# Hybrid convolution, S5 and mixture-of-experts layer: gathers issued two blocks ahead, a last stage without GpSimd, and the last blocks drained one by one

### Which function is being tuned?

```python
h2 = modulate(rms_norm(x, g_ffn), shift2, scale2)
# ... each token picks 6 of 64 experts; its rows are sorted by expert and padded to whole blocks
def expert_block(args):
    tok, wt, e = args
    xb = h[tok]                                      # gather
    yb = (silu(xb @ w1[e]) * (xb @ w3[e])) @ w2[e]   # 1024 -> 2 x 256 -> 1024
    return yb * wt[:, None]
routed = zeros_like(h).at[tok_buf].add(ys)           # scatter-add
ffn = swiglu(h2, ws1, ws3, ws2) + routed
x = x + gate2 * ffn
out = rms_norm(x, g_final)
```

### Which lines change?

In step i GpSimd now issues the gather of block i+2, and then the adding DMA of block i-2. It waits for the token numbers of block i+2 and for the transposes of block i, whose buffer is reused. In the drain TensorE runs the w2 product of the last block but one before it turns the last block's hidden rows, and the last product writes another pair of PSUM banks, so that it waits for no copy. In the last stage the odd sums are loaded once the odd adding DMAs have landed and the even sums once the even ones have; VectorE does all the adding, first a pass over the odd sums, then one over the even sums, and GpSimd nothing. A small square root is run ahead on ScalarE.

```diff
@@ gpsimd
+            gp.wait_ge(s_slot, 3)
+            gp.wait_ge(s_xgt, 1)
+            gather(0)
...
             def pair(j):
                 for i, b, ticks in ((2 * j + 1, 1, 4 * j - 1), (2 * j + 2, 0, 4 * j + 1)):
                     first = isinstance(i, int) and i == 1
-                    reached(gp, s_slot, i + 2)
-                    reached(gp, s_xgt, i)
+                    reached(gp, s_slot, i + 3)
+                    reached(gp, s_xgt, i + 1)
                     settled(0 if first else ticks)
-                    gather(1 - b)
+                    gather(b)
...
-            p.memset(pwt[:, 0, 0:1], 0.0).then_inc(s_fin, 1)
-
-            for i in range(NT):
-                gp.wait_ge(s_x[i], 64)
-                tt(ffn[:, i], ffn[:, i], ffn1[:, i], ALU.add).then_inc(s_both, 1)
@@ sync
-            q.wait_ge(s_fin, 1)
+            n_blocks = q.value_load(nblk[0:1, 0:1], min_val=NE, max_val=MAX_BLOCKS)
+            q.wait_ge(s_sc[1], 16 * (n_blocks // 2))
             for i in range(NT):
-                q.dma_start(ffn[:, i], ffn_v[0][:, i]).then_inc(s_x[i], 16)
                 q.dma_start(ffn1[:, i], ffn_v[1][:, i]).then_inc(s_x[i], 16)
+            q.wait_ge(s_sc[0], 16 * (n_blocks // 2) + 16)
+            for n, tiles in enumerate(EVEN):
+                q.dma_start(ffn[:, tiles], ffn_v[0][:, tiles]).then_inc(s_even[n], 16)
@@ scalar
             act.wait_ge(s_e2, last)
-            act.wait_ge(s_sc[0], 16 * (n_blocks // 2))
+            act.wait_ge(s_sc[1], 16 * (n_less_2 // 2))
             rows_out(1)
             act.wait_ge(s_e2, last + 1)
-            rows_out(0)
+            act.wait_ge(s_sc[0], 16 * (n_blocks // 2))
+            rows_out(0, bank=4)
+            a.activation(rs[:, 0, 0:1], eps[:], ACT.Sqrt).then_inc(s_rms, 1)
@@ tensor
             pe.wait_ge(s_ehe, last)
+            product2(e, 1)
             pe.wait_ge(s_eh, last + 1)
             hidden_turn(0)
-            product2(e, 1)
             pe.wait_ge(s_ehe, last + 1)
-            pe.wait_ge(s_ey, last)
-            product2(e_last, 0)
+            product2(e_last, 0, bank=4)
@@ vector
-            dve.wait_ge(s_ey, last)
+            dve.wait_ge(s_sc[1], 16 * (n_less_2 // 2))
             pick_rows(last - 1, 1)
...
             dve.wait_ge(s_fbc, 32)
+            for i in range(NT):
+                f = ffn1[:, i]
+                dve.wait_ge(s_x[i], 48)
+                step(tt(f, f, gate2[:], ALU.mult))
+                step.run(tt(x1[:, i], x1[:, i], f, ALU.add))
+            step.settle()
             for i in range(NT + 1):
                 if i < NT:
                     f = ffn[:, i]
-                    dve.wait_ge(s_both, i + 1)
+                    dve.wait_ge(s_even[min(i, 2 + i // 4)], 32)
                     step(tt(f, f, gate2[:], ALU.mult))
```

More of the change, by code:

```diff
@@ L87, in layer_kernel @@
     PER_M = 4
+    EVEN = (slice(0, 1), slice(1, 2), slice(2, 4), slice(4, 8))
     assert (PAIRS - 2) % RUN == 0 and NT == 8 and KC == 8 and D_SSM == 2 * P and S == 64 and FK == 2
@@ L252, in layer_kernel @@
         held_w = [small(f"held_w{b}", 1) for b in range(2)]
-        nblk = small("nblk", 1, I32)
+        nblk = small("nblk", 2, I32)
         eblk = small("eblk", 2)
@@ L286, in layer_kernel @@
         s_x = [sem(f"tile_loaded{i}") for i in range(NT)]
-        s_ada0 = [sem(f"w_ada_first{n}") for n in range(4)]
+        s_ada0 = [sem(f"w_ada_first_then_even_sums{n}") for n in range(4)]
         s_row0 = sem("first_rows")
@@ L404, in layer_kernel @@
         s_sc = [sem(f"rows_scattered{b}") for b in range(2)]
-        s_fin = sem("experts_summed")
+        s_even = s_ada0
         s_fbc = sem("final_rows_loaded")
@@ L409, in layer_kernel @@
         s_res = sem("result_ready")
-        s_both = sem("both_sums_added")
         s_out = sem("result_stored")
@@ L831, in _ @@
             n_blocks = act.value_load(nblk[0:1, 0:1], min_val=NE, max_val=MAX_BLOCKS)
+            n_less_2 = act.value_load(nblk[0:1, 1:2], min_val=NE - 2, max_val=MAX_BLOCKS - 2)
             def turned_high(i, b):
@@ L838, in turned_high, with rows_out @@
                                  ps[:, 4 + kq, :].rearrange("p (k c) -> p k c", k=4), ACT.Copy).then_inc(s_xgA, 1)
-            def rows_out(b):
-                a.activation(yo[b][:].rearrange("c (n f) -> c n f", n=2), ps[:, 6:8, :], ACT.Copy).then_inc(s_ey, 1)
+            def rows_out(b, bank=6):
+                a.activation(yo[b][:].rearrange("c (n f) -> c n f", n=2), ps[:, bank:bank + 2, :], ACT.Copy)\
+                 .then_inc(s_ey, 1)
             def silu(b):
@@ L1219, in hidden_turn, with product2 @@
                 mm.then_inc(s_eht, 1)
-            def product2(e, b):
+            def product2(e, b, bank=6):
                 w = w2t[:].rearrange("p q k n -> p (q k) n")
@@ L1225, in product2 @@
                     for k in range(FK):
-                        mm = t.matmul(ps[:, 6 + n, :], hidT[b][:, k, :],
+                        mm = t.matmul(ps[:, bank + n, :], hidT[b][:, k, :],
                                       w[:, bass.ds(third(e) * FK + k, 1), n * 512:(n + 1) * 512],
@@ L1624, in r_blocks @@
                 step(v.tensor_reduce(eblk[:, 0:1], rsm[:, NB, :], AX.X, ALU.add))
-                step(v.tensor_copy(nblk[:], rsm[:, PE_, NE - 1:NE]))
+                step.run(v.tensor_copy(nblk[:, 0:1], rsm[:, PE_, NE - 1:NE]))
+                step(ts(nblk[:, 1:2], rsm[:, PE_, NE - 1:NE], -2.0, None, ALU.add))
                 step(v.tensor_copy(ends[:], rsm[0:1, PE_, :]))
@@ L1716, in _ @@
             n_blocks = dve.value_load(nblk[0:1, 0:1], min_val=NE, max_val=MAX_BLOCKS)
+            n_less_2 = dve.value_load(nblk[0:1, 1:2], min_val=NE - 2, max_val=MAX_BLOCKS - 2)
             def hidden(b):
@@ L1756, in _ @@
                 if i:
-                    dve.wait_ge(s_rms, 2 * NT + i)
+                    dve.wait_ge(s_rms, 2 * NT + 1 + i)
                     step(v.reciprocal(rs[:, 4, one(i - 1)], rs[:, 4, one(i - 1)]))
@@ L1916, in _ @@
             gp.wait_ge(s_sc[1], 16 * (n_blocks // 2))
+            gp.wait_ge(s_xg[0], 16 * (n_blocks // 2) + 32)
             gp.wait_ge(s_xg[1], 16 * (n_blocks // 2) + 16)
             settled(2 * last + 1)
-            p.memset(pwt[:, 0, 0:1], 0.0).then_inc(s_fin, 1)
-            for i in range(NT):
-                gp.wait_ge(s_x[i], 64)
-                tt(ffn[:, i], ffn[:, i], ffn1[:, i], ALU.add).then_inc(s_both, 1)
 INPUTS = ["x", "c", "w_ada", "b_ada", "g_mix", "w_in", "conv_w", "conv_b", "g_conv", "lam_re", "lam_im", "log_dt",
```

### Where does the old version spend its time?

How to read it: one execution, slowest core, us unless ns; L and a number is a source line. 1 busy time by engine, 2 the same in 40 slices (tenths; PEclk the granted TensorE clock), 3 DMA queues, 4 the chain that set the end, 5 groups by cost and what they waited for, 6 DMA issues and landing times.

```text
span 1702.1 us, 24886 instructions
## 1 busy us (share of the span) xinstructions
PE 1509.5 (89%) x5962; PEld 942.0 (55%) x5964; DVE 950.4 (56%) x1880; ACT 595.1 (35%) x886; POOL 479.8 (28%) x504
## 2 busy tenths in 40 slices
PE   6898999999899998888999988989999998999930
PEld 3555454454444446666666666756676666766620
DVE  4454555313333547565775756565565556677719
ACT  5101000112211115444554544444444445456512
POOL 0980000000000002342433333332333333334334
PEclk9898999999999998999999999999999999999975
DMA  9612334302302517797898897777777779799854
GB/s 311 172 41 96 97 112 141 107 0 111 142 38 111 199 60 298 234 323 251 282 332 263 278 311 269 206 251 246 211 231 272 242 251 308 232 346 327 253 155 189
DMA packets 115860, 353.10 MB, mean 207 GB/s; under 512 B 22825, under 2 KB 59626, under 8 KB 90866
## 3 DMA queue, kind: packets, MB, share of 16 engines
q1 hardware_dynamic: 90058, 279.30, 43.5%
q0 software_dynamic: 24048, 68.71, 18.4%
q10 hardware_dynamic: 1720, 4.67, 0.7%
HBM read 309.68 MB, written 61.36 MB: 218 GB/s over the span
## 4 chain that ended last, share of the span: by engine, by line
PE 59%; DMA 21%; issue 8%; DVE 5%; POOL 3%; ACT 2%; SPq 1%; ACTq 0%; DVEq 0%; POOLq 0%
DMA xg<-h_d,slot_id 20%; PE ps L998 14%; PE ps L1226 10%; PE ps L1075 6%; PE ps L1210 4%; PE ps L1212 4%; PE ps L1211 4%; PE ps L1198 4%; PE ps L1154 2%; POOL ffn_d L1868 2%; PE ps L957 2%; PE ps L914 2%; PE ps L1175 1%; DVE x L1755 1%; PE ps L1125 1%
## 5 line engine op out<-in xcount | busy, mean ns | idle before, releaser
L1226 PE MATMUL ps<-w2t,hidT 128*128 x664 | 330.0, 643 | 1.5 <-ACT yo L841 1.5
L1706 DVE TENSOR_TENSOR w_parts<-w_raw,w_parts (+1 forms) x256 | 296.5, 1220 | 45.7 <-ACT w_parts L807 39.9
L1210 PE MATMUL ps<-w_parts,xgh 128*128 (+1 forms) x664 | 294.4, 443 | 5.4 <-DVE xgl L1697 5.4
L1888 POOL TENSOR_TENSOR pwt<-pwt 128x1 f32<-128x1 f32 x165 | 129.4, 784 | 589.6 <-ACT yo L841 581.8
L807 ACT ACTIVATE w_parts<-w_raw (+1 forms) x256 | 249.7, 1046 | 49.5 <-issue 45.7
L1212 PE MATMUL ps<-w_parts,xgl 128*128 (+1 forms) x664 | 262.2, 395 | 0.0
L1211 PE MATMUL ps<-w_parts,xgh 128*128 (+1 forms) x664 | 260.3, 392 | 0.0
L998 PE MATMUL ps<-hT,win 128*128 128x512 f32 x576 | 251.4, 593 | 1.5 <-ACT U L696 0.8
L1226 PEld LDWEIGHTS ps<-w2t,hidT 128*128 128x128 f32 x664 | 129.4, 206 | 136.2 <-issue 136.2
L1868 POOL DMA_INDIRECT ffn_d<-yo,row_id x83 | 178.5, 2150 | 18.4 <-issue 18.1
L998 PEld LDWEIGHTS ps<-hT,win 128*128 128x128 f32 x576 | 107.9, 190 | 132.2 <-issue 131.0
(11 more groups left out here) (319 smaller groups left out, 1529.0 us busy)
## 6 DMA issues: line engine op xcount, KB each, us to landing
w_raw<-in_w SPq DMA_DIRECT2D x128, 1024.0 KB, 9.5
w2t<-in_w SPq DMA_DIRECT2D x64, 1024.0 KB, 9.1
wada<-in_w_ada SPq DMA_DIRECT2D x16, 1024.0 KB, 5.3
win<-in_w_in SPq DMA_DIRECT2D x18, 512.0 KB, 6.1
ada<-in_w_ada SPq DMA_DIRECT2D x4, 2048.0 KB, 16.9
ffn<-ffn_d SPq DMA_DIRECT2D x16, 512.0 KB, 9.3
ffn_d<-zrow SPq DMA_DIRECT2D x10, 512.0 KB, 5.0
x_tok<-in_x SPq DMA_DIRECT2D x8, 512.0 KB, 6.4
```

The costliest lines, as they stand in the source:

```text
L1210: t.matmul(ps[:, b, :], xgh[b][:, k, :], high[:, :, k, :], start=(k == 0), stop=False)
L1226: mm = t.matmul(ps[:, 6 + n, :], hidT[b][:, k, :], w[:, bass.ds(third(e) * FK + k, 1), n * 512:(n + 1) * 512], start=(k == 0), stop=(k == ...
L1706: tt(w_parts[:, bass.ds(low, W13 // 4)], raw[:, bass.ds(low - W_LO, W13 // 4)], w_parts[:, bass.ds(high_of(e) + n * (W13 // 4), W13 // 4)] ...
L1888: tt(pwt[:, 2, 0:1], pwt[:, 3, 0:1], pwt[:, 3, 0:1], ALU.mult).then_inc(s_tick, 1)
```

### How fast was the old version?

| what | value |
|---|---|
| time, median of 3 runs | 1696.28 us (1694.67 to 1699.2) |
| the profiled execution: its own time, its span | 1703.9 us, 1702.1 us |
| TensorE busy over the span | 1509.5 us, 89% |
| first transposes of a block, no wait | start at 1592.31, next block's at 1602.65, 10.34 us |
| w2 product (8 matmuls) in that block | 3.68 us |
| w2 product in the block from 1054.62 | 5.03 us |
| 740 to 900 us: TensorE busy, granted clock, DMA share, rate | 148.17 us, 0.98, 0.88, 292 GB/s |
| 1200 to 1350 us: the same | 141.50 us, 0.97, 0.75, 242 GB/s |
| gather, adding DMA: median from issue to landing | 9.8 us, 10.0 us |
| the gathers that TensorE waited for | 29 |
| the last two adding DMAs: odd issued, even issued, both landed | 1635.80, 1640.62, 1646.76 us |
| the first pair of loaded tiles is added by GpSimd from | 1651.82 us |

### Did it help?

The kernel now needs 6.5% less time.

The kernel after takes 1587.99 us (median of 4 runs, 1584.96 to 1590.17); the kernel before, timed beside it, 1696.47 us. The ratio is 0.935, with a 95% interval of 0.9329 to 0.9371: 108.5 us less.

A forecast was written before the change was run, and what follows sets the result against it. TensorE was taken to set the pace in the block loop, with one large wait, 77.6 us for gathered rows. Sum: 1696.3 - 58 (waits) - 14 (clock) - 2 (last stage and drain) = 1622 us, range 1592 to 1662.

The forecast's parts named there:

- 58 us of waits: Block loop: three quarters of TensorE's 77.6 us wait for gathered rows goes, as DMA engines are busy 0.88 from 740 us.
- 14 us of clock: Block loop: 14 us come back from slow w2 products, out of up to 1.35 us for each of 29.
- The gather is issued too close to the use of its rows.: Block loop: gather issued behind an adding DMA, rows come 13.4 us later; median landing 9.8 us is about one block.
- It gets 16.9 us instead of 10.3.: Block loop: gather issued 3.8 us into the block has 16.9 us until its rows are needed, more than the 13.4 us.
- The place in front of the adding DMA: Block loop: the gather goes out before that block's adding DMA, where it had been behind one; no size given.
- The last stage and the drain, 2 us: After the block loop: VectorE's 51 us of passes start near 1647 and end near 1698; with the drain 2 us saved.
- The rival, that the DMA engines are the limit (1704 us): Block loop: earlier gathers push back the weights, waits grow before weight products, 1704 us; slower by over 0.3% given 0.05.

### Why the prediction named the right cause and came out too cautious

The kernel got 108.5 us faster (1696.5 to 1588.0 us), and the main cause is that TensorE no longer waits for gathered rows: 77.5 us of such waits in the block loop of the trace before, none in the trace after, and with them went 39.3 us of TensorE's busy time, which matmuls at its slower clock had cost. With the edit of GpSimd's loop alone the kernel took 1586.8 us; with the new drain and last stage alone 1697.1 us. Predicted were 1622 us, with 1592 us as the lower bound, so the measured time lies 4 us below the range. The steps that failed are two terms of the sum, the 58 us of waits and the 14 us of clock: the traces show 73.7 and 39.3 us.

- **"The gather is issued too close to the use of its rows."** Right. The lead is the time from the issue of a gather to the moment when TensorE is ready for its rows. In before it is 8.5 us at least and 10.5 us at the median, and the gathers land after 9.8 us at the median, 14.4 us at the longest; 29 of them were late. With the gather issued earlier but an adding DMA (the one by which GpSimd adds finished rows to the sum) still right in front of it, the kernel took 1584.8 us and waited for no row. Its lead was 11.4 us at least and 12.7 us at the median, its longest landing 12.1 us, and the closest gather had 0.6 us to spare. So the lead is enough without the place.
- **"It gets 16.9 us instead of 10.3."** Nearly: 15.9 us in the trace after, as GpSimd issues the gather 1.1 us after the slot numbers are there. The 10.3 us hold for no gather in particular: in before the lead runs from 8.5 to 17.8 us, and the longest wait, 5.7 us, came at a lead of 8.7 us.
- **The place in front of the adding DMA** the prediction mentioned only as a fact of the timeline. It is not idle: with the gather in front of the adding DMA but issued so late that its lead was only 9.0 us at the median, the kernel took 1617.4 us with 21.3 us of waits. So this order is good for about three quarters of the gain without more lead, as the longest landing falls from 14.4 to 10.8 us. Lead and place are two ways to the same thing, and each covers most of what the other would give; their gains do not add.
- **"I take three quarters of the wait, 58 us."** This is the first of two terms that were mis-sized: all 77.5 us went, and other waits of TensorE grew by only 3.8 us, so idle time in the loop fell by 73.7 us. The reason given was that DMA engines busy 0.88 of the time would be in the way. They did get busier, 0.96 at 327 GB/s from 740 to 900 us, and TensorE was busy for all 160 us of that stretch. What counts is whether the longest landing is inside the lead, and with 15.9 us against 10.7 us there were 5 us to spare. The longest landing could have grown by nearly half before it cost anything. Of the 3.8 us by which other waits grew, 3.2 us lie in the last block, where TensorE waits for the last expert.
- **"14 us of clock."** The second and larger miss: TensorE's busy time in the loop fell by 39.3 us with the same matmuls. The prediction looked only at the w2 product (3.68 us at the full clock, 5.03 us in the block from 1054.62). Over the loop those products gave back 22.4 us, in sixteen blocks; but the transposes ahead of them ran slow too and gave back 11.3 us (99.2 to 87.9 us). The remaining 6 us are found by subtraction, and no single line of the trace holds them. Per slow block that is 2.5 us, not 1.35. The prediction had put the most that could come back at 1.35 us for each of 29 slow products, 39 us, and took 14 us of it without a reason. That this most agrees with the measured 39.3 us is luck: only sixteen products were slow, and each slow block cost nearly twice as much.
- **The last stage and the drain, 2 us.** 1.2 us by the traces, not resolved by the timing (with drain and last stage alone changed, ratio 0.9979, 0.995 to 1.0007). VectorE needs 49.9 us where 51 were forecast, and starts 24.7 us after the last w1/w3 matmul where 23.7 were forecast. Moving the additions from GpSimd to VectorE is worth nearly nothing here: GpSimd's adds ran beside VectorE and slowed its passes, but VectorE now does sixteen passes over the odd sums that it did not do before.
- **The rival, that the DMA engines are the limit (1704 us).** It fell as a forecast, but there is a part of it that is true. In before the longest landing comes down when there is less traffic: with 0.875 MB of the 3 MB of weights per expert not loaded, the longest landing was some 11.2 us and the kernel took 1623.5 us; with the adding DMA made a plain write it was 12.4 us and 1626.4 us. A short lead then lets a long landing reach TensorE. But traffic by itself is not enough: the kernel after moves the same bytes in less time (304 against 269 GB/s in the loop) and its longest landing is 10.7 us. The change takes away the short lead, and the adding DMA in front of the gather with it.

With the measured terms the sum is 1696.3 - 73.7 - 39.3 - 1.2 = 1582 us. It misses the measured time by 6 us, as the profiled execution of before was 7.4 us above its median and that of after 1.6 us.

What the clock does, the trace of the kernel before shows in two blocks. The brackets give TensorE's idle time just before the transposes:

```profile
1041.17 1.16 PE L1198 MATMUL ps<-ident,xg 128*128 128x128 f32 x8 [1.57 <-DMA xg<-h_d,slot_id]
...
1042.37 3.68 PE L1226 MATMUL ps<-w2t,hidT 128*128 x8
...
1054.62 1.40 PE L1198 MATMUL ps<-ident,xg 128*128 128x128 f32 x8 [2.84 <-DMA xg<-h_d,slot_id]
...
1056.07 5.03 PE L1226 MATMUL ps<-w2t,hidT 128*128 x8
```

After 1.57 us without work the product runs at full speed, after 2.84 us it does not. Over the trace before, the w2 product was slow thirteen times after the fourteen longest waits for rows, and three times after the fifteen shorter ones, so the length of the single wait does not settle it: one of 3.07 us was followed by a fast product, one of 2.03 us by a slow one. A single w2 matmul takes 592 ns at least and at the median, and 1202 ns at most, which is the ratio of the two clock levels, 2.4 and 1.2 GHz. The Trainium skill, page "TensorE: Matmul & The Clock Gate", section "What's actually happening", names the same two levels and says that a TensorE without work falls to the lower one; by that, the trace agrees. In the kernel with the gather in front but issued late, no wait was longer than 2.0 us and only one of its 21 waits was followed by a slow product; of the 29.4 us that it takes more than the kernel after, 21.3 us are the waits themselves.

On the traffic, the Trainium skill, page "DMA: Bandwidth & Descriptors", section "Issuing engines are not separate DMA queues", says that DMAs of different issuing engines run on the same 16 DMA engines and interleave. The run with fewer weights agrees: the weights are issued by SyncE and the gathers by GpSimd, and with 0.875 MB fewer weights per expert the longest gather took some 11.2 us instead of 14.4 us.

The next limit shows in the trace after, in the last block: ScalarE waits 7.25 us for the last expert's weights, the copy of the hidden rows stands behind that, and TensorE waits 3.23 us. The blocks from the third on take 10.34 us each.

```profile
1495.58 3.90 ACT L810 ACTIVATE w_parts<-w_raw  x4 [7.25 <-SPq L568]
...
1500.96 3.69 PE L1233 MATMUL ps<-w2t,hidT 128*128 x8 [3.23 <-ACT hidT L852]
```

What stays open: whether the place shortens the landing because the adding DMA's packets are no longer ahead in the same queue, or because the gather meets less traffic at that time. For the first speaks the order of landing in before: each of the 80 gathers from the fifth on landed after the adding DMA issued just ahead of it, and of the pair issued at 1038.42 and 1041.20 the adding DMA landed after 12.5 us, the gather after 13.4 us, 3.7 us behind it. But the order alone does not show that the one delayed the other. The kernel with both an early gather and an adding DMA ahead (median 9.1 us) and the one with a plain write in place of the adding (median 9.9 us) moved time and traffic together, and no run separates them. The kernel with the gather in front but late also issued its adding DMA later than before, 2.1 us behind the gather, so its shorter landing is that of both moves.

### What carries over to other kernels?

For a transfer that is started ahead, compare the shortest lead with the longest landing in the trace, not the medians: the waits are the tail beyond the lead, and where the shortest lead is the longer of the two no transfer can be late. That is the safe side: with 11.4 us of shortest lead and 12.1 us of longest landing still none was late here, as they were not the same gather. In the kernel after, with a lead past it, a DMA share of 0.91 in place of 0.82 made no gather late. Where an engine issues several transfers in program order, look for one that is ready early but stands behind a wait that belongs to another; putting it in front buys lead without a buffer more. And a wait of TensorE costs more than its own length where it is long enough for the clock to fall: here 39.3 us on top of 77.5 us, so count the slow transposes and products behind it as well.

### What did the runs show of the hardware that was not expected?

- An adding DMA directly in front of a gather that goes out early costs that gather little: 9.1 us at the median and 12.1 us at most, against 8.3 and 10.7 us with the gather in front.
- Writing without adding took the share of GpSimd's queue from 18.4% to 11.4% of the 16 engines with the same packets and bytes, but left the median landing of a gather at 9.9 us.
- Taking 29% of the experts' weight bytes away shortened the median landing by 0.4 us (9.6 to 9.2 us, over the half of the gathers whose landing both traces hold) and the longest by some 3.2 us: the effect is in the tail.
- The granted clock was 1.00 over 740 to 1500 us with TensorE busy for 757.7 of the 760 us; in before it was 0.96 with 702.2 us busy. On this kernel a busier TensorE had the higher clock throughout.
- GpSimd adding beside it slowed VectorE's passes over 1024 columns from 1.22 us to 3.25 to 3.37 us, as these lines of before show; each GpSimd add took 3.3 us:

```profile
1654.39 16.43 POOL L1923 TENSOR_TENSOR ffn<-ffn,ffn 128x1024 f32<-128x1024 f32 x5 [0.23 <-DMA ffn<-ffn_d]
...
1655.52 3.25 DVE L1755 TENSOR_TENSOR x<-x,ffn 128x1024 f32<-128x1024 f32 x1
1658.69 3.37 DVE L1754 TENSOR_TENSOR ffn<-ffn,gate 128x1024 f32<-128x1024 f32 x1
```
